# Forgetting attention by query tile, with the output projection of each tile between the units of the next

## The chip, the cores and the metric

One core of a Trainium2 chip runs the whole program once. The metric is the device time of that run in microseconds (us). The core has a matrix engine (PE, with PEld for its weight loads), a vector engine (DVE), a scalar engine (ACT), GpSimd (POOL), and DMA queues that SP and POOL issue to. PE runs at one of two clocks, 1.2 or 2.4 GHz; the profile shows the granted clock as a share of the full one, so 0.50 is 1.2 GHz and 1.00 is 2.4 GHz.

## The reference, cut to what matters

The program is a chain of two transformer blocks on 512 tokens of width 1024, in fp32. The second block puts 16 meta tokens ahead of the tokens and runs two mixers on the same input: an mLSTM (output `y_m`, width 512) and forgetting attention (`y_f`, 8 heads of 64). One projection follows, and then a mixture of experts ("peer").

```python
qh = _rmsnorm(heads(q), g_q); kh = _rmsnorm(heads(k), g_k)
c = cumsum(log_sigmoid(f_pre))                      # per head
logits = einsum('bhtd,bhsd->bhts', qh, kh) * scale + c[t] - c[s]
p = softmax(where(s <= t, logits, -inf))
y_f = einsum('bhts,bhsd->bhtd', p, vh)
...
h_res = h_res + concatenate([y_m, y_f], axis=-1) @ w_out      # 1024 x 1024
h_res = h_res[:, N_META:]
h_res = h_res + _peer(_rmsnorm(h_res, norm_ffn), ...)
```

## The kernel before, in words

`mixers` runs the second block's mixers as stages. The one that the change rewrites is `stage_forgetting_attention`. Its work is cut into 32 units, a unit being one head `h` of one query tile `i` of 128 tokens (four tiles). Units go head by head: the four tiles of head 0, then those of head 1, and so on. For a unit with `i+1` key tiles and the 16 meta keys:

- PE computes `scores` (L2395, two matmuls of half the width each: 72, 136, 200 or 264 columns for tiles 0 to 3), three units ahead.
- DVE forms `logits` (L2480, two instructions), masks the last 128 columns (L2486), takes the row maximum (L2490) and negates it (L2494).
- ACT takes the exponentials and their sum (L2445), two units ahead.
- PE transposes the weights 128 columns at a time (`turn`, L2405 into the first of two PSUM banks, L2412 into the second), with one small transpose for the meta keys. ACT (L2452, L2453) and DVE (L2501) copy them to SBUF.
- PE multiplies them with the values (`mix`, L2424): `i+1` matmuls of 128 rows and one of 16.
- DVE inverts the sum (L2515) and scales the result into `y` (L2525).

Each engine's program is written out by hand in loops over the units; semaphores alone tie them together. Two further jobs sit between the units on DVE. `keys.scale` (L2343 reciprocal, L2345) normalises the keys of a pair of heads for half the columns; there are eight, the first two ahead of the units. `MlstmOut.advance` (L2270 to L2295) normalises the mLSTM output in nine steps, five of them on 128x2048 elements, with one square on ACT (L2257) and one root on POOL (L2261, waiting on DVE's L2285). Ahead of the units PE runs eight 128x512 matmuls whose result is never read (`WARM`, L2431).

The next stage, `stage_proj_turned` "o2", starts when attention is over. It transposes `y` (L1265), splits activations (L1289, L1294, L1306) and weights (L404 and L416 on ACT, L433 and L440 on POOL, L421 on DVE) into a high and a low fp32r part, and forms each product as three fp32r passes (L162, L163, L164, 64 matmuls of 128x512 each). DVE adds the result to the residual (L1316). The weights come through a ring of two raw 1 MB buffers (L350): two chunks are ordered long before, the other two and the first two of `peer_query` during the stage. After it a norm begins (L231, L278, transposes L268) and then the peer's query matmuls (L2620).

Of the kernel before, what the change touches and what calls it, by code (L numbers as in the profile page):

```python
# [24 lines left out]
P = 128  # L25
# [2210 lines left out]
class MlstmOut:  # L2236
# [27 lines left out]
    def advance(self, dve, k):  # L2264
# [24 lines left out]
        elif k == 7:  # L2289
            dve.wait_ge(self.step, 5)  # L2290
            dve.wait_ge(self.loaded, 16)
            nc.vector.tensor_tensor(ym, ym, self.gb[:, :].unsqueeze(1).to_broadcast([P, TT, HM * DM]), ALU.mult).then_inc(self.step, 1)
        else:
            dve.wait_ge(self.step, 6)
            nc.vector.tensor_tensor(ym, ym, self.so[:, :, :], ALU.mult)  # L2295


class KeyScale:
# [5 lines left out]
    def __init__(self, nc, core, ctx, k_t, ps):  # L2304
# [6 lines left out]
        self.part = lambda u: k_t[:, u // 2, u % 2 * HALF2:(u % 2 + 1) * HALF2]  # L2311
# [36 lines left out]
WARM = 8  # L2348
OUT_FROM, OUT_EVERY = 5, 3
KEYS_AT = {1: 2, 3: 3, 8: 4, 10: 5, 16: 6, 18: 7}  # L2350


def stage_forgetting_attention(nc, core, qk, v, rq, negc, y, beside):
# [4 lines left out]
    (scored, biased, step, shifted, expd, turned_a, turned_b, act_taken, dve_taken, mixed, weighted) = map(sem, (  # L2358
        "scored", "biased", "step", "shifted", "expd", "turned_a", "turned_b", "scalar_taken", "vector_taken", "mixed", "weighted"))
    ident = core.c[:, C_IDENT:C_IDENT + P]  # L2360
    U = [(h, i) for h in range(HF) for i in range(TT)]
    nb = lambda u: sum(1 for w in range(u + 1) if U[w][1] >= 2)
    with core.stage() as ctx:
        lg = sb(nc, ctx, "fa_lg", [P, 2, T2])
        pt = sb(nc, ctx, "fa_pt", [P, 2, 5, P])
        sm = sb(nc, ctx, "fa_sm", [P, 3, 4])
        sc = [banks(nc, ctx, f"fa_sc{e}", 2) for e in range(2)]
        tp = banks(nc, ctx, "fa_tp", 2)
        po = banks(nc, ctx, "fa_po", 2)
        out = MlstmOut(nc, core, ctx, *beside)  # L2370
        inverted = stage_head_scale(nc, core, "hf", qk[:, 0:4, META:], 4, [i * P for i in range(TT)], rq[:, :, :], tp[0])
        keys = KeyScale(nc, core, ctx, qk[:, 4:8, :], [po[0], po[1], tp[1]])
        block = core.open_block(ctx)
        width = lambda i: META + P * (i + 1)
        col = lambda u, k: sm[:, u % 3, k:k + 1]

        @block.sync
        def _(sp):
            out.load(sp)

        @block.gpsimd
        def _(pool):
            out.root(pool)

        @block.tensor
        def _(pe):
            def scores(u):
                h, i = U[u]
                if i == 0 and h % 2 == 0:
                    pe.wait_ge(keys.scaled, h + 2)  # L2390
                half, hw = slice(64 * (h % 2), 64 * (h % 2) + 64), width(i) // 2
                if u >= 2:
                    pe.wait_ge(biased, u - 1)
# [3 lines left out]
                last.then_inc(scored, 1)  # L2397
            def turn(u):
                h, i = U[u]
                pe.wait_ge(expd, u + 1)  # L2400
                if u:
                    pe.wait_ge(act_taken, u)
# [12 lines left out]
            def mix(u):  # L2415
                h, i = U[u]
                if u >= 2:
                    pe.wait_ge(weighted, u - 1)
                pe.wait_ge(act_taken, u + 1)
                if i >= 2:  # L2420
                    pe.wait_ge(dve_taken, nb(u))
# [8 lines left out]
            for n in range(WARM):  # L2430
                nc.tensor.matmul(po[n % 2][:, :], ident, core.e[:, C_LEVEL:C_LEVEL + 512], start=True, stop=True)  # L2431
            turn(0)
            for u in range(len(U)):
                if u + 3 < len(U):
                    scores(u + 3)
                if u + 1 < len(U):
                    turn(u + 1)
                mix(u)

        @block.scalar  # L2440
        def _(act):
            def exp(u):
                i = U[u][1]
                act.wait_ge(shifted, u + 1)
                nc.scalar.activation(lg[:, u % 2, 0:width(i)], lg[:, u % 2, 0:width(i)], ACT.Exp, bias=col(u, 1), accum_out=col(u, 2)).then_inc(expd, 1)  # L2445

            def take(u):
                act.wait_ge(turned_a, u + 1)
                if u >= 2:
                    act.wait_ge(mixed, u - 1)  # L2450
                n = min(2, U[u][1] + 1)
                nc.scalar.activation(pt[0:META, u % 2, 0, :], tp[0][0:META, 0:P], ACT.Copy)  # L2452
                nc.scalar.activation(pt[:, u % 2, 1:1 + n, :], tp[0][:, P:P + n * P].rearrange("p (j t) -> p j t", t=P), ACT.Copy).then_inc(act_taken, 1)  # L2453
# [4 lines left out]
            for u in range(len(U)):  # L2458
# [4 lines left out]
                if u == OUT_FROM + 3 * OUT_EVERY + 1:  # L2463
                    out.square(act)

        @block.vector
        def _(dve):
            own = Marks(dve, step)

            def logits(u):  # L2470
# [3 lines left out]
                if u >= 2:  # L2474
                    dve.wait_ge(turned_a, u - 1)
# [859 lines left out]
```

## Time and profile before

| what | value |
|---|---|
| median of 3 runs | 3031.1 us (3027.63 to 3033.08) |
| profiled execution: span (the only time of its own that the profile gives) | 3143.4 us |
| mean granted PE clock | 0.864 |
| PE, DVE, ACT, POOL busy | 80, 58, 31, 37 % |
| attention and projection stages, 1514.3 to 1716.3 us | 202.0 us |

The span is that of one execution with the profiler on; the median is that of executions without it. Shares are means over the whole span. The 202.0 us run from the first logits of the attention to the end of the projection's last add, and they fall on stretches of either clock.

### The profile page before, as it was taken

How to read it: one execution, taken by the hardware profiler on the slowest of the kernel's cores; microseconds unless marked ns; L12 is line 12 of the kernel's file. 1: busy time of each engine (PE TensorE's matmuls, PEld its weight loads, DVE VectorE, ACT ScalarE, POOL GpSimd, SP SyncE). 2: the span in 40 equal slices, each digit the busy share in tenths (PEclk: the TensorE clock that was granted, in tenths of full speed). 3: DMA queues.
4: the chain of work that ended last, by engine and by line, in shares of the span. 5: the costliest groups of instructions: out<-in, count | busy, mean ns of one | idle time of the engine just before them, and what ended most of it. 6: DMA issues, size and time to landing. Idle time of an engine off the chain costs nothing. (4 is left out here: it accounts for less than half of the span.)

```text
span 3143.4 us, 31729 instructions
## 1 busy us (share of the span) xinstructions
PE 2513.9 (80%) x10649; PEld 1759.3 (56%) x10649; DVE 1811.6 (58%) x3538; ACT 976.6 (31%) x2413; POOL 1153.0 (37%) x1001
## 2 busy tenths in 40 slices
PE   6998998898999888999998799976001337999995
PEld 5667888776867777986676544432001235444442
DVE  5664333543212841613562779887877779555555
ACT  4532333223122532423322233332003777111111
POOL 0003233432422123000002266655666643555554
PEclk9999998999998989899658899988555558999998
DMA  3221000222322012221002699998999875999998
GB/s 124 81 68 41 14 14 16 81 82 68 107 70 91 1 41 68 82 81 55 4 1 87 244 363 360 328 354 323 349 375 367 333 287 192 405 402 396 397 398 316
DMA packets 215791, 586.63 MB, mean 187 GB/s; under 512 B 21968, under 2 KB 75632, under 8 KB 215376
## 3 DMA queue, kind: packets, MB, share of 16 engines
q0 software_dynamic: 110592, 402.70, 34.1%
q1 hardware_dynamic: 105040, 181.94, 16.7%
q8 instruction: 84, 1.38, 0.2%
q14 instruction: 75, 0.61, 0.1%
HBM read 582.38 MB, written 2.20 MB: 186 GB/s over the span
## 5 line engine op out<-in xcount | busy, mean ns | idle before, releaser
L2902 POOL DMA_INDIRECT expert_weights<-in_peer_u,expert_ids x384 | 371.6, 968 | 207.2 <-issue 108.1
L3187 PE MATMUL ex_lone<-expert_weights,ex_diag 128*128 128x512 f32 x512 | 246.7, 636 | 65.1 <-ACT ex_diag L3059 47.2
L2962 DVE CUSTOM_DVE_ANT_0 expert_weights<-expert_weights,ex_lone 128x1024 f32<-128x1024 f32 x244 | 282.3, 1217 | 25.2 <-issue 25.2
L3217 PE MATMUL qu_qp<-weights_raw,expert_weights 128*128 128x512 f32 x512 | 244.9, 600 | 7.4 <-DMA weights_raw<-in_peer_v 6.3
L3217 PE MATMUL qu_sp<-weights_raw,expert_weights 128*128 128x512 f32 x512 | 240.6, 592 | 0.0
L3048 ACT ACTIVATE ex_small<-expert_dots 128x1 f32<-128x1 f32 x256 | 51.1, 200 | 558.8 <-DVE expert_dots L2962 496.2
L3187 PEld LDWEIGHTS ex_lone<-expert_weights,ex_diag 128*128 128x128 f32 x512 | 102.2, 204 | 198.7 <-issue 194.8
L2902 POOL DMA_INDIRECT expert_weights<-in_peer_v,expert_ids x128 | 125.6, 981 | 138.4 <-PE ex_lone L3187 74.0
L3217 PEld LDWEIGHTS qu_qp<-weights_raw,expert_weights 128*128 128x128 f32 x512 | 92.1, 189 | 142.8 <-issue 74.9
L3217 PEld LDWEIGHTS qu_sp<-weights_raw,expert_weights 128*128 128x128 f32 x512 | 97.3, 190 | 122.5 <-issue 122.5
L2962 DVE CUSTOM_DVE_ANT_0 expert_weights<-expert_weights,ex_build 128x1024 f32<-128x1024 f32 x122 | 142.0, 1217 | 32.0 <-ACT ex_build L3112 14.2
L3210 PE MATMUL ex_build<-ex_hots 128*128 128x128 f32 x344 | 75.4, 389 | 94.1 <-ACT ex_hots L3101 54.0
L3201 PE MATMUL ex_build<-consts,expert_keys 128*128 128x128 f32 x4 | 1.4, 449 | 182.4 <-DVE expert_gates L2974 182.4
L2962 DVE CUSTOM_DVE_ANT_0 xn<-xn 128x1024 f32<-128x1024 f32 x64 | 78.5, 1226 | 98.2 <-DMA xn<-in_peer_u,expert_ids 98.1
L976 POOL TENSOR_TENSOR dc_em<-dc_dec,early_consts 128x512 f32<-128x512 f32 x8 | 11.2, 1416 | 329.6 <-ACT dc_dec L941 329.6
L3210 PEld LDWEIGHTS ex_build<-ex_hots 128*128 128x128 f32 x344 | 64.8, 281 | 104.4 <-ACT ex_hots L3101 61.4
L2902 POOL DMA_INDIRECT x_sb<-in_peer_v,expert_ids x64 | 64.7, 1012 | 126.7 <-DVE x_sb L2993 116.8
L162 PE MATMUL pd_ps<-h_t_hi,pd_w_hi 128*128 128x512 f32 x256 | 104.7, 409 | 4.3 <-DVE pd_w_lo L421 4.3
L3201 PEld LDWEIGHTS ex_build<-consts,expert_keys 128*128 128x128 f32 x4 | 0.6, 204 | 183.5 <-DVE expert_gates L2974 183.5
L164 PE MATMUL pd_ps<-h_t_hi,pd_w_lo 128*128 128x512 f32 x256 | 102.4, 400 | 0.0
L163 PE MATMUL pd_ps<-h_t_lo,pd_w_hi 128*128 128x512 f32 x256 | 101.4, 396 | 0.0
L2902 POOL DMA_INDIRECT xn<-in_peer_u,expert_ids x64 | 85.0, 1328 | 19.5 <-issue 19.5
(541 smaller groups left out, 6642.0 us busy)
## 6 DMA issues: line engine op xcount, KB each, us to landing
weights_raw<-in_peer_v SPq DMA_DIRECT2D x128, 512.0 KB
weights_raw<-in_a_w_in SPq DMA_DIRECT2D x24, 1024.0 KB
weights_raw<-in_b_w_in SPq DMA_DIRECT2D x16, 1024.0 KB
weights_raw<-in_w_in SPq DMA_DIRECT2D x14, 1024.0 KB
weights_raw<-in_peer_query SPq DMA_DIRECT2D x11, 1024.0 KB
weights_raw<-in_a_w_out SPq DMA_DIRECT2D x8, 1024.0 KB
weights_raw<-in_b_w_out SPq DMA_DIRECT2D x8, 1024.0 KB
expert_weights<-in_peer_u,expert_ids POOLq DMA_INDIRECT x384
```

The source lines that it names most:

```text
L162: nc.tensor.matmul(out, lhs[0], rhs[0], start=start, stop=False)
L163: nc.tensor.matmul(out, lhs[0], rhs[1], start=False, stop=False)
L164: return nc.tensor.matmul(out, lhs[1], rhs[0], start=False, stop=stop)
L976: nc.gpsimd.tensor_tensor(w4(em[j][:, :]), w4(dec[j][:, :]), core.e[:, C_LE:C_LE + P].unsqueeze(1).to_broadcast([P, TT, P]), ALU.mult).the ...
L2902: nc.gpsimd.indirect_dma_start(out=row, out_offset=None, in_=table, in_offset=bass.IndirectOffsetOnAxis(ap=ids[:, tile, s:s + 1], axis=0)) ...
L2962: nc.vector.tensor_tensor_reduce(u, u, row, 1.0, 0.0, ALU.mult, ALU.add, dot[:, tile % 2, s:s + 1]).then_inc(dotted, 1)
L3048: then(nc.scalar.activation(small[:, 0, at:at + 1], dot[:, tile % 2, s:s + 1], ACT.Gelu))
L3187: last = nc.tensor.matmul(acc[FIRST][half][:, :], diag[:, s % DIAGS, :], v_row(FIRST, s)[:, half * 512:(half + 1) * 512], start=False, sto ...
L3201: last = nc.tensor.transpose(build_ps[at % 2][:, n * P:(n + 1) * P], src, ident)
L3210: last = nc.tensor.matmul(build_ps[at % 2][:, t * P:(t + 1) * P], hot(g, 1)[:, t, :], hot(g, 0)[:, t, :], start=True, stop=True)
L3217: last = nc.tensor.matmul(acc[tile][half][:, :], w_t[:, k, b, :], v_block(b)[:, half * 512:(half + 1) * 512], start=False, stop=b == BLOCK ...
```

## The change

The units go tile by tile: all eight heads of tile 0, then of tile 1. When a tile's eight units are mixed, its rows of `y` are complete, and their output projection is done between the units of the next tile by a new class `TileOut`: two groups of four transposes (`turn_half`, L2379 in the changed kernel), four pieces of four plain fp32 128x512 matmuls (`piece`, L2395), two adds to the residual (L2401). The last tile's projection comes behind its units. There is no o2 stage any more; all weight chunks are read anew for every tile, 16 chunks of 1 MB through the two raw buffers, each ordered when the piece two before it is done. The transposed activations lie in the mLSTM's dead `mqk` tensor.

The 16 meta keys of a tile's eight heads are gathered by POOL, transposed once (L2440) and multiplied once as a 128x512 matmul against a block-diagonal of the meta values (`mix_meta`, L2538). Sums are inverted and applied once per tile (`invert` L2649, `weigh` L2654). ACT copies all transposes; one PSUM bank serves them all. The eight matmuls `WARM` are gone. `keys.scale` and the mLSTM steps move to the first eleven units. In the changed kernel scores are L2510, turns L2521, mixes L2532, logits L2631.

```diff
-        self.part = lambda u: k_t[:, u // 2, u % 2 * HALF2:(u % 2 + 1) * HALF2]
+        self.part = lambda u: k_t[:, u % 4, u // 4 * HALF2:(u // 4 + 1) * HALF2]
...
-WARM = 8
-OUT_FROM, OUT_EVERY = 5, 3
-KEYS_AT = {1: 2, 3: 3, 8: 4, 10: 5, 16: 6, 18: 7}
-
-
-def stage_forgetting_attention(nc, core, qk, v, rq, negc, y, beside):
+OUT_FROM, OUT_EVERY = 1, 1
+Y_AT, PIECES_AT, ADDS_AT = (2, 3), (3, 4, 6, 7), (5, 8)
+KEYS_AT = {0: 2, 2: 3, 4: 4, 6: 5, 8: 6, 10: 7}
...
+class TileOut:
...
+    def loads(self, sp):
+        for q in range(2, self.w.chunks):
+            sp.wait_ge(self.pieced, q - 1)
+            self.ring.order(sp, self.w, q, q % 2)
+        for b in range(2):
+            sp.wait_ge(self.pieced, self.w.chunks - 1 + b)
+            self.ring.order(sp, self.following, b, b)
...
+    def piece(self, pe, t, c):
+        g, part = divmod(c, 2)
+        q = 4 * t + c
+        pe.wait_ge(self.ring.loaded[q % 2], 16 * (self.base + q // 2) + 16)
+        if part == 0 and (t or g):
+            pe.wait_ge(self.added, 2 * t + g if t < TT - 1 else 2 * t)
+        w = self.w.shaped(self.ring.raw[q % 2])
+        for k in range(4):
+            last = self.nc.tensor.matmul(self.banks_of(t, g)[:, :], self.turned[:, 4 * part + k, :], w[:, k, :], start=(part == 0 and k == 0), stop=(part == 1 and k == 3))
+        last.then_inc(self.pieced, 1)
...
+    def add(self, dve, t, g):
+        dve.wait_ge(self.pieced, 4 * t + 2 * g + 2)
+        x = self.core.x[:, t, g * 512:(g + 1) * 512]
+        self.nc.vector.tensor_tensor(x, x, self.banks_of(t, g)[:, :], ALU.add).then_inc(self.added, 1)
...
+class MetaKeys:
...
+    def spread_values(self, pe, bank):
+        pe.wait_ge(self.copied, 1)
+        self.nc.tensor.matmul(bank[:, :], self.copies[:, :, :].rearrange("m h k -> m (h k)"), self.v[0:META, 0, :], start=True, stop=True).then_inc(self.spread, 1)
...
+    def gather(self, pool, i, h, exps):
+        self.nc.gpsimd.tensor_copy(self.exps[:, i % 2, h, :], exps).then_inc(self.gathered, 1)
...
+    def turn(self, pe, i, to):
+        pe.wait_ge(self.gathered, HF * (i + 1))
+        self.nc.tensor.transpose(to, self.exps[:, i % 2, :, :].rearrange("p h m -> p (h m)"), self.core.c[:, C_IDENT:C_IDENT + P]).then_inc(self.turned, 1)
...
-    U = [(h, i) for h in range(HF) for i in range(TT)]
-    nb = lambda u: sum(1 for w in range(u + 1) if U[w][1] >= 2)
+    U = [(h, i) for i in range(TT) for h in range(HF)]
...
+            meta.copy_identity(pool)
+            for u, (h, i) in enumerate(U):
+                pool.wait_ge(expd, u + 1)
+                if h == 0 and i >= 2:
+                    pool.wait_ge(meta.turned, i - 1)
+                meta.gather(pool, i, h, lg[:, u % 2, 0:META])
+                if u == OUT_FROM + 5 * OUT_EVERY:
+                    out.root(pool)
...
-                for j in range(min(3, i + 2)):
-                    rows, c, _t = S_TILES[j]
-                    last = nc.tensor.transpose(tp[0][0:rows, j * P:(j + 1) * P], lg[:, u % 2, c:c + rows], ident)
-                last.then_inc(turned_a, 1)
-                if i >= 2:
-                    if nb(u) > 1:
-                        pe.wait_ge(dve_taken, nb(u) - 1)
-                    for j in range(3, i + 2):
-                        rows, c, _t = S_TILES[j]
-                        last = nc.tensor.transpose(tp[1][:, (j - 3) * P:(j - 2) * P], lg[:, u % 2, c:c + rows], ident)
-                    last.then_inc(turned_b, 1)
+                    pe.wait_ge(taken, turns_before(u))
+                for j in range(1, i + 2):
+                    _rows, c, _t = S_TILES[j]
+                    last = nc.tensor.transpose(tp[:, (j - 1) * P:j * P], lg[:, u % 2, c:c + P], ident)
+                last.then_inc(turned, 1)
...
-                for j in range(i + 2):
-                    rows, c, _t = S_TILES[j]
-                    last = nc.tensor.matmul(po[u % 2][:, 0:DF], pt[0:rows, u % 2, j, :], v[0:rows, j, h * DF:(h + 1) * DF], start=(j == 0), stop=(j == i + 1))
+                if h == 0 and i >= 1:
+                    pe.wait_ge(meta.kept, i)
+                if h == 0 and i >= 2:
+                    pe.wait_ge(weighted, i - 1)
+                pe.wait_ge(taken, turns_before(u) + 1)
+                for j in range(1, i + 2):
+                    last = nc.tensor.matmul(po[i % 2][:, h * DF:(h + 1) * DF], pt[:, u % 2, j - 1, :], v[:, j, h * DF:(h + 1) * DF],
+                                            start=(h == 0 and j == 1), stop=False, skip_group_check=True)
...
+            def mix_meta(i):
+                pe.wait_ge(meta.kept, i + 1)
+                nc.tensor.matmul(po[i % 2][:, :], meta.exps_t[:, :], meta.values, start=False, stop=True, skip_group_check=True).then_inc(tiled, 1)
...
-            for n in range(WARM):
-                nc.tensor.matmul(po[n % 2][:, :], ident, core.e[:, C_LEVEL:C_LEVEL + 512], start=True, stop=True)
             turn(0)
             for u in range(len(U)):
                 if u + 3 < len(U):
                     scores(u + 3)
                 if u + 1 < len(U):
                     turn(u + 1)
+                    if last_of_tile(u + 1):
+                        i = U[u + 1][1]
+                        if i >= 1:
+                            pe.wait_ge(weighted, i)
+                        meta.turn(pe, i, meta_turned(i))
                 mix(u)
+                if last_of_tile(u):
+                    mix_meta(U[u][1])
+                if u in halves_at:
+                    turn_half(*halves_at[u])
+                if u in pieces_at:
+                    piece(*pieces_at[u])
+            for half in range(2):
+                turn_half(TT - 1, half)
+            for c in range(4):
+                piece(TT - 1, c)
...
-                dve.wait_ge(expd, u + 1)
-                inverse = own.mark(nc.vector.reciprocal(col(u, 3), col(u, 2)))
-                if u + 1 < len(U):
-                    take(u + 1)
-                own.after(inverse)
-                dve.wait_ge(mixed, u + 1)
+                if h == 0 and i >= 1:
...
-                nc.vector.tensor_scalar(y[:, i, HM * DM + h * DF:HM * DM + (h + 1) * DF], po[u % 2][:, 0:DF], col(u, 3), None, ALU.mult).then_inc(weighted, 1)
+                if u in adds_at:
+                    proj.add(dve, *adds_at[u])
+            weigh(TT - 1, invert(TT - 1))
+            proj.add(dve, TT - 2, 1)
+            for g in range(2):
+                proj.add(dve, TT - 1, g)
...
-                stage_forgetting_attention(nc, core, fqk, vf, rq, negc, y, (nd, emcol[:, :, :], so, a["m_out_norm_2"], y))
-        stage_proj_turned(nc, core, "o2", y, add_to_x(nc, core))
+                stage_forgetting_attention(nc, core, fqk, vf, rq, negc, y, (nd, emcol[:, :, :], so, a["m_out_norm_2"], y), mqk)
...
-        Weights(a["w_out_2"], KD, groups=wide(0, 2)), Weights(a["peer_query"], KD, 0, 8),
+        Weights(a["w_out_2"], KD, groups=wide(0, 2) * TT), Weights(a["peer_query"], KD, 0, 8),
```

Three places in the order of instructions follow; names are output <- inputs. On PE before, a few units from the beginning of the attention (`fa_sc` are scores, `fa_tp` the transposes, `fa_po` the mixed values):

```order
L2424 MATMUL fa_po<-vf,fa_pt 128x64 x2
L2395 MATMUL fa_sc<-fqk_t 128x72 x2
L2405 MATMUL fa_tp<-consts,fa_lg 16x128
L2405 MATMUL fa_tp<-consts,fa_lg 128x128 x2
L2412 MATMUL fa_tp<-consts,fa_lg 128x128
L2424 MATMUL fa_po<-vf,fa_pt 128x64 x3
L2395 MATMUL fa_sc<-fqk_t 128x136 x2
L2405 MATMUL fa_tp<-consts,fa_lg 16x128
L2405 MATMUL fa_tp<-consts,fa_lg 128x128 x2
```

In the changed kernel, three units of tile 1 (units 10 to 12), with the first two pieces of tile 0's projection (`fa_oa` is the accumulator, `mqk_t` the transposed `y`):

```order
L2521 MATMUL fa_tp<-consts,fa_lg 128x128 x2
L2532 MATMUL fa_po<-vf,fa_pt 128x64 x2
L2379 MATMUL fa_tp<-consts,y 128x128 x4
L2510 MATMUL fa_sc<-fqk_t 128x136 x2
L2521 MATMUL fa_tp<-consts,fa_lg 128x128 x2
L2532 MATMUL fa_po<-vf,fa_pt 128x64 x2
L2379 MATMUL fa_tp<-consts,y 128x128 x4
L2395 MATMUL fa_oa<-weights_raw,mqk_t 128x512 x4
L2510 MATMUL fa_sc<-fqk_t 128x136 x2
L2521 MATMUL fa_tp<-consts,fa_lg 128x128 x2
L2532 MATMUL fa_po<-vf,fa_pt 128x64 x2
L2395 MATMUL fa_oa<-weights_raw,mqk_t 128x512 x4
```

The unit keeps its three steps but loses the 16-row transpose and one matmul; eight transposes of `y` and the pieces of four 128x512 matmuls come between units.

On DVE before, a stretch of the first units:

```order
L2480 SCALAR_TENSOR_TENSOR fa_lg<-fa_sc,rq,negc 128x264 x2
L2486 TENSOR_TENSOR fa_lg<-fa_lg,early_consts 128x128
L2490 TENSOR_REDUCE fa_sm<-fa_lg 128x1
L2494 TENSOR_SCALAR fa_sm<-fa_sm 128x1
L2515 RECIPROCAL fa_sm<-fa_sm 128x1
L2501 COPY fa_pt<-fa_tp 128x128
L2343 RECIPROCAL ks_rt<-ks_rt 128x264
L2345 SCALAR_TENSOR_TENSOR fqk_t<-fqk_t,ks_g,ks_rt 128x264
L2525 TENSOR_SCALAR y<-fa_po,fa_sm 128x64
```

In the changed kernel the same engine at units 1 to 3 of tile 0 (`mo_r` belongs to the mLSTM output, `ks_rt` and `fqk_t` to the key scaling):

```order
L2631 SCALAR_TENSOR_TENSOR fa_lg<-fa_sc,rq,negc 128x72 x2
L2637 TENSOR_TENSOR fa_lg<-fa_lg,early_consts 128x128
L2641 TENSOR_REDUCE fa_sm<-fa_lg 128x1
L2645 TENSOR_SCALAR fa_sm<-fa_sm 128x1
L2273 TENSOR_TENSOR mo_r<-mo_r,em_col 128x16
L2343 RECIPROCAL ks_rt<-ks_rt 128x264
L2345 SCALAR_TENSOR_TENSOR fqk_t<-fqk_t,ks_g,ks_rt 128x264
L2631 SCALAR_TENSOR_TENSOR fa_lg<-fa_sc,rq,negc 128x72 x2
L2637 TENSOR_TENSOR fa_lg<-fa_lg,early_consts 128x128
L2641 TENSOR_REDUCE fa_sm<-fa_lg 128x1
L2645 TENSOR_SCALAR fa_sm<-fa_sm 128x1
```

The reciprocal, the scaling and the copies per unit are gone, and after every unit's logits stands a step of the mLSTM output or of the key scaling, or both.

On SP, which orders the DMA transfers, before, from the attention to the peer's first weights:

```order
L2253 DMA mo_gain<-in_m_out_norm 128x512
L136 UNCONDITIONAL_BRANCH
L1251 UNCONDITIONAL_BRANCH
L350 DMA weights_raw<-in_w_out 128x4x512 x2
L350 DMA weights_raw<-in_peer_query 128x8x256 x2
```

and in the changed kernel:

```order
L2253 DMA mo_gain<-in_m_out_norm 128x512
L350 DMA weights_raw<-in_w_out 128x4x512 x14
L350 DMA weights_raw<-in_peer_query 128x8x256 x2
L136 UNCONDITIONAL_BRANCH
L2975 UNCONDITIONAL_BRANCH
```

The two ordered ahead of the attention stand in front of both pieces; two chunks behind a stage boundary become fourteen inside the stage, and the peer's first two follow them without a boundary.

## Rows read from the trace of the kernel before

**Rows 1.** Stretches of attention and projection: us, each engine's busy time, granted clock, DMA.

```profile
1514.30:1522.30 8.00, 7.93 (x24) 3.92 (x23) 2.65 (x10) 2.37 (x5) 0.00 (x0) 1.00 0.00 0
1522.30:1527.80 5.50, 5.02 (x29) 3.43 (x27) 4.07 (x14) 1.56 (x6) 0.00 (x0) 1.00 0.00 0
1527.80:1656.30 128.50, 122.86 (x427) 93.94 (x426) 83.32 (x240) 33.39 (x119) 2.91 (x1) 0.50 0.00 1
...
1684.90:1716.30 31.40, 30.60 (x135) 24.96 (x133) 5.50 (x8) 1.92 (x1) 4.78 (x2) 1.00 0.22 67
```

**Rows 2.** Groups by line from 1514 to 1657: busy, mean ns, idle before, releaser.

```profile
L2343 DVE RECIPROCAL ks_rt<-ks_rt 128x264 f32<-128x264 f32 x6 | 10.8, 1802 | 6.6 <-issue 4.8 <-PE fa_po L2424 1.7
...
L2431 PE MATMUL fa_po<-early_consts,consts 128*128 128x512 f32 x16 | 7.1, 599 | 0.0
...
L2261 POOL TENSOR_TENSOR mo_r<-mo_r,consts 128x16 f32<-128x16 f32 x1 | 2.9, 2907 | 121.3 <-DVE mo_r L2285 121.3
...
L2279 DVE TENSOR_TENSOR y<-nd,mo_r 128x2048 f32<-128x2048 f32 x1 | 2.3, 2293 | 1.7 <-PE fa_po L2424 1.7
```

**Rows 3.** Waits from 1522 to 1656: us in total, times, longest.

```profile
ACT fa_lg L2445 <- DVE fa_sm L2494: 92.3, 29, 6.2
...
PE fa_tp L2405 <- ACT fa_pt L2453: 5.6, 6, 1.4
```

**Rows 4.** PE in order of time, first units: start us, us.

```profile
1523.06 1.15 PE L2395 MATMUL fa_sc<-fqk_t 64*128 64x264 f32 x4
1524.14 0.49 PE L2405 MATMUL fa_tp<-consts,fa_lg 128*16 128x128 f32 x3
1524.57 0.80 PE L2424 MATMUL fa_po<-vf,fa_pt 16*128 16x64 f32 x4
1525.30 0.66 PE L2395 MATMUL fa_sc<-fqk_t 64*128 64x72 f32 x4
...
1526.96 1.02 PE L2424 MATMUL fa_po<-vf,fa_pt 16*128 16x64 f32 x6
```

**Rows 5.** PE in order of time, later units.

```profile
1593.68 1.13 PE L2395 MATMUL fa_sc<-fqk_t 64*128 64x72 f32 x4
...
1607.76 2.12 PE L2395 MATMUL fa_sc<-fqk_t 64*128 64x264 f32 x4
```

**Rows 6.** DVE in order of time, the first two units.

```profile
1514.36 0.49 DVE L2480 SCALAR_TENSOR_TENSOR fa_lg<-fa_sc,rq,negc 128x72 f32<-128x72 f32 x2 [1.64 <-PE fa_sc L2395]
...
1515.62 0.62 DVE L2480 SCALAR_TENSOR_TENSOR fa_lg<-fa_sc,rq,negc 128x136 f32<-128x136 f32 x2
...
1517.07 0.15 DVE L2494 TENSOR_SCALAR fa_sm<-fa_sm 128x1 f32<-128x1 f32 x1
```

**Rows 7.** DVE in order of time, one key scaling.

```profile
1593.85 1.80 DVE L2343 RECIPROCAL ks_rt<-ks_rt 128x264 f32<-128x264 f32 x1 [1.87 <-issue]
1595.68 0.49 DVE L2345 SCALAR_TENSOR_TENSOR fqk_t<-fqk_t,ks_g,ks_rt 128x264 f32<-128x264 f32 x1
```

**Rows 8.** Groups by line of the projection stage, 1656 to 1717.

```profile
L162 PE MATMUL o_ps<-o_w_hi,o_h_hi 128*128 128x512 f32 x64 | 26.6, 416 | 7.2 <-POOL o_w_lo L433 7.2
...
L1316 DVE TENSOR_TENSOR x_sb<-x_sb,o_ps 128x512 f32<-128x512 f32 x8 | 5.5, 688 | 36.0 <-PE o_ps L164 36.0
...
L1289 ACT ACTIVATE o_h_hi<-o_tp 128x512 fp32r<-128x512 f32 x4 | 2.4, 598 | 0.5 <-PE o_tp L1265 0.5
```

**Rows 9.** Window attention of the block before, as Rows 1.

```profile
1060.00:1100.00 40.00, 34.65 (x290) 30.30 (x288) 34.98 (x73) 23.72 (x86) 7.63 (x19) 1.00 0.01 1
```

**Rows 10.** The norm behind the projection, as Rows 1; PE runs only its transposes.

```profile
1721.70:1725.50 3.80, 3.77 (x18) 3.77 (x19) 2.13 (x4) 3.10 (x3) 0.34 (x1) 0.50 1.07 372
1725.50:1727.50 2.00, 1.92 (x16) 1.68 (x14) 1.99 (x4) 0.00 (x0) 0.00 (x0) 0.92 0.20 76
```

**Rows 11.** SP's weight transfers, then the stretch of the first one as Rows 1.

```profile
1662.28 18.54 SPq L350 DMA_DIRECT2D weights_raw<-in_w_out  x2
...
1663.30:1667.00 3.70, 3.70 (x22) 3.16 (x21) 0.69 (x1) 0.60 (x1) 0.00 (x0) 1.00 0.85 288
```

More of the change, by code:

```diff
@@ L2367, in stage_forgetting_attention @@
         sc = [banks(nc, ctx, f"fa_sc{e}", 2) for e in range(2)]
-        tp = banks(nc, ctx, "fa_tp", 2)
+        tp = banks(nc, ctx, "fa_tp", 1)[0]
+        oa = banks(nc, ctx, "fa_oa", 1)[0]
         po = banks(nc, ctx, "fa_po", 2)
         out = MlstmOut(nc, core, ctx, *beside)
-        inverted = stage_head_scale(nc, core, "hf", qk[:, 0:4, META:], 4, [i * P for i in range(TT)], rq[:, :, :], tp[0])
-        keys = KeyScale(nc, core, ctx, qk[:, 4:8, :], [po[0], po[1], tp[1]])
+        meta = MetaKeys(nc, core, ctx, v)
@@ L2373, in stage_forgetting_attention @@
+        inverted = stage_head_scale(nc, core, "hf", qk[:, 0:4, META:], 4, [i * P for i in range(TT)], rq[:, :, :], tp)
+        keys = KeyScale(nc, core, ctx, qk[:, 4:8, :], [po[0], po[1], oa])
+        proj = TileOut(nc, core, y, spare, lambda t, g: sc[0][0] if t == TT - 1 and g else oa, weighted, out.finished)
         block = core.open_block(ctx)
@@ L2375, in stage_forgetting_attention @@
         col = lambda u, k: sm[:, u % 3, k:k + 1]
+        meta_turned = lambda i: po[(i + 1) % 2][:, 3 * P:4 * P]
+        halves_at = {HF * (t + 1) + at: (t, half) for t in range(TT - 1) for half, at in enumerate(Y_AT)}
+        pieces_at = {HF * (t + 1) + at: (t, c) for t in range(TT - 1) for c, at in enumerate(PIECES_AT)}
+        adds_at = {HF * (t + 1) + at: (t, g) for t in range(TT - 1) for g, at in enumerate(ADDS_AT)}
+        halves_through = lambda u: sum(1 for at in halves_at if at <= u)
+        turns_before = lambda u: u + halves_through(u - 2)
+        turns_before_half = lambda t, half: HF * (t + 1) + Y_AT[half] + 2 + 2 * t + half if t < TT - 1 else len(U) + 2 * t + half
         @block.sync
@@ L2379, in _ @@
             out.load(sp)
+            proj.loads(sp)
         @block.gpsimd
         def _(pool):
-            out.root(pool)
+            meta.copy_identity(pool)
[6 more added lines that the diff above has]
+                    out.root(pool)
         @block.tensor
@@ L2388, in scores @@
                 h, i = U[u]
-                if i == 0 and h % 2 == 0:
-                    pe.wait_ge(keys.scaled, h + 2)
+                if i < 2 and h % 2 == 0:
+                    pe.wait_ge(keys.scaled, 4 * i + h // 2 + 1)
                 half, hw = slice(64 * (h % 2), 64 * (h % 2) + 64), width(i) // 2
+                if u == 1:
+                    pe.wait_ge(meta.placed, 1)
                 if u >= 2:
@@ new lines, in mix, with turn_half, piece @@
+                last.then_inc(mixed, 1)
+            def mix_meta(i):
+                pe.wait_ge(meta.kept, i + 1)
+                nc.tensor.matmul(po[i % 2][:, :], meta.exps_t[:, :], meta.values, start=False, stop=True, skip_group_check=True).then_inc(tiled, 1)
+            def turn_half(t, half):
+                pe.wait_ge(taken, turns_before_half(t, half))
+                proj.turn(pe, t, half, tp).then_inc(turned, 1)
+            def piece(t, c):
+                if c < 2:
+                    pe.wait_ge(taken, turns_before_half(t, c) + 1)
+                elif (t, c) == (TT - 1, 2):
+                    pe.wait_ge(biased, len(U) - 1)
+                proj.piece(pe, t, c)
@@ L2426, in _ @@
+            meta.spread_values(pe, sc[1][1])
             keys.sums(pe)
@@ L2462, in _ @@
                     take(u + 1)
-                if u == OUT_FROM + 3 * OUT_EVERY + 1:
+                    if last_of_tile(u + 1):
+                        i = U[u + 1][1]
+                        if i:
+                            act.wait_ge(tiled, i)
+                        meta.keep(act, i, meta_turned(i))
+                if u == OUT_FROM + 3 * OUT_EVERY:
                     out.square(act)
+                if u in halves_at:
+                    keep_half(*halves_at[u])
+            for half in range(2):
+                keep_half(TT - 1, half)
         @block.vector
@@ L2508, in _ @@
                 shift(u, top(u, causal(u)))
-            take(0)
             for u, (h, i) in enumerate(U):
```

100 lines of the change are left out of this document (73 added, 27 removed).

## The prediction

> **What bounds the kernel now.** I read the clock by stretches first, since PE runs at two speeds. The attention and the projection take 202.0 us together, from 1514.3 to 1716.3 [rows 1], and everything behind them starts from their end, so the change is worth what these 202.0 us become. In the long stretch from 1527.8 to 1656.3 PE is busy for 122.86 of 128.50 us, 96 %, at a granted clock of 0.50, while DVE is busy for 83.32. PE at 1.2 GHz is the bound of the attention. The waits agree: ACT waits 92.3 us for the maxima that DVE forms from PE's scores, and PE loses 5.6 us in six places to ACT's copies [rows 3]. In the last stretch of the projection PE is 30.60 of 31.40 us busy at 1.00. The same kind of units ran at 1.00 in window attention, where PE was only 34.65 of 40 us busy [rows 9]. So two things count: how much work PE has, and at which clock it does it.
>
> **The work that goes, comes and moves.** An fp32 matmul makes two records (eight matmuls of `WARM` are x16), a transpose one. Eight 128x512 matmuls take 7.1 us at full clock [rows 2], 0.89 each; a piece of four is 3.6. The projection becomes 16 pieces, 57 us at full clock, instead of three passes of 64 matmuls (26.6, 25.9 and 25.7 us of overlapping records, the first line being [rows 8]) with their splits and waits: the groups' PE time is hardly less. The saving can only come from work beside it and from the clock.
>
> A unit at full clock, by start times in [rows 4]: scores of 264 columns 1.08 us, of 72 columns 0.66, so about 0.80 and 0.94 for 136 and 200; three transposes 0.43, that is 0.14 each; a mix of two 0.73, and 0.22 more for each further matmul (1.02 against 0.80). Without the meta transpose and matmul, a unit of tile 0 to 3 takes 1.3, 1.81, 2.31 and 2.81 us. At 0.50 the scores take 1.13 against 0.66 and 2.12 against 1.15 [rows 4, 5], about 1.8 times.
>
> *Front: up to the first piece, behind unit 11.* Here DVE leads. A unit costs it 1.26 us in tile 0 and 1.53 in tile 1 [rows 6]; a key scaling 2.32 [rows 7]; a wide mLSTM step 2.29 [rows 2]. Before, these ran beneath 128 us of PE; now all lie in eleven units. First two logits, exponential and first turn 2.9; then 6 x 1.26 + 5 x 1.53 + 6 x 2.32 + 5 x 2.29 = 40.6, small steps 0.9, the first `weigh` 0.9. POOL's root takes 2.9 [rows 2] and stands between two of POOL's gathers; logits two units later wait for the gather, of which I charge 0.9 (0 if DVE is late anyway, 2.9 if not). `spread_values`, a 512-column matmul ahead of the key sums, charged 1.0 (0.9 at full clock, 1.8 at half, partly hidden). PE then runs up from the last key scaling to the piece: scores, turn, mix and half, 3.8. Sum 51.0. PE has about 2.2 us of work per unit here even at half clock, under DVE's 3.5, so its clock is unimportant in this part.
>
> *First piece.* 3.6 at full clock, 7.1 at half; I take 6.0, nearer to half, because the stretch ahead of it leaves PE idle.
>
> *Rest of tile 1.* Four units 7.2, wider scores of the next tile 0.4, three pieces 10.7, meta transpose and its 512-column matmul 1.0: 19.3.
>
> *Tile 2.* Eight units 18.5, wider scores 0.4, four pieces 14.2, eight transposes of `y` 1.1, meta 1.0, and 0.7 for the one PSUM bank, which ACT must empty (0.60 for 128x512 [rows 8]) before the next turn: 35.9. DVE has about 1.9 us per unit here, less than PE.
>
> *Tile 3.* Eight units 22.5, less three scores that have no successor 3.2, the rest as before 17.0: 36.3.
>
> *Tail.* Last `weigh`, transposes and copies 2.0, four pieces 14.2, last add 0.7 [rows 8]. Chunks: one of 1 MB is there 4.7 us after its order (1662.28 to 1667.00 [rows 11]). Between units an order stands two units and a piece ahead of its use, over 7 us, and is hidden. In the tail only one piece of 3.6 lies between, so the last two pieces wait about 2.0 in all (0 to 4). Sum 18.9.
>
> *Stalls of PE between units.* Nothing at all is one bound; window attention's 13 % [rows 9] on some 51 us of units is the other, 7. I take 2.5, nearer to the attention's own 4 % idle [rows 1].
>
> Behind the stage the peer's first two chunks are now ordered after the last two pieces. Its norm needs 11.2 us (1716.3 to 1727.5 [rows 10]), longer than two landings of 4.7, so I charge nothing; uncovered it would be 2. `WARM`'s 7.1 us go, together with the whole stage boundary; both are already in the sum, since it is built from nothing.
>
> Total 51.0 + 6.0 + 19.3 + 35.9 + 36.3 + 18.9 + 2.5 = 169.9 us in place of 202.0: 32.1 less. The profiled execution had a span of 3143.4 us, 112 above the median of the runs; I take the difference to be the same in both, as the stage holds computation only: 3031.1 - 32 = 2999 us (and a span near 3111).
>
> **What the clock does is the step on which all rests.** The sum takes 1.00 from the first piece on. For it: window attention held 1.00 for 40 us at 87 % busy, with the same three steps to a unit [rows 9]. Against it: the clock fell to 0.50 at 1527.8, five us after `WARM`, and stayed there under a PE that was 96 % busy [rows 1]. What differs is that the pieces of 128x512 come four to a tile. Transposes make up a fifth of a unit (0.42 of 2.31). The profile has a stretch of transposes alone: 18 of them at 0.50, and the 16 records behind them at 0.92 [rows 10]; so in this kernel they did lift the clock. The Trainium skill, page "TensorE: Matmul & The Clock Gate", section "Part 4: PE-mode transpose", says that the clock does not engage for transpose mode, as it does not count as busy in the same way. By that rule the stretches of units would sink to 0.50, and the time would be that of the first rival, 3015; the trace disagrees with it in the stretch just named.
>
> **The rivals.**
>
> *The clock sinks in the four units between two bursts of pieces.* In tiles 2 and 3 four units run without a piece. At 1.8 times they cost 4 x 2.31 x 0.8 = 7.4 and 4 x 2.81 x 0.8 = 9.0 more: 3015 us. For: the fall at 1527.8. Against: window attention has no pieces at all and kept 1.00. In the same page of the Trainium skill, section "A second HAM failure mode: psum-queue depth-cycling", a kernel that cycles through PSUM banks is said to idle briefly between groups of matmuls and to swing between the clocks. The trace agrees with such a swing here (0.50 and 1.00 alternate [rows 1]).
>
> *The other side: the clock stays at 0.50 to the end.* Then the 107.7 us of PE work from the rest of tile 1 on become 194, the first piece 7.1, and the stage 257: 55 more than now, 3086 us. For: the present attention. Against: the pieces are the same matmuls that ran at 1.00 in `WARM` and in the projection. It decides as soon as 37 % of the work behind the front runs at half clock (32.1 of the 87 us between the two cases).
>
> *PE and ACT in lockstep over the one bank.* With one bank for all transposes PE may wait for ACT at every unit: 5.6 us in six places [rows 3] is 0.93 each, over 24 units 22 in place of the 2.5: 3019 us. For: two banks become one. Against: PE has scores and a mix between two turns, 1.5 us and more, and ACT's copy takes up to 0.60.
>
> *The front runs better.* No stalls (2.5), first piece at full clock (2.4), PE's run-up beneath DVE (3.8), no wait for POOL (0.9): 9.6 less, 2989 us.
>
> **How the numbers follow.** Forecast 0.53, sinking clock 0.17, half clock throughout 0.09, lockstep 0.11, better front 0.10. The forecast's own bounds are 2993 (no stalls, no load waits, root hidden) to 3007 (stalls 7, peer loads 2, piece 0 at half). For 8 in 10 the range must take in the sinking clock and most of the lockstep case on one side and half of the better front on the other: 2985 to 3024. A measurement of this kernel can tell about 0.2 %, 6 us, from no change, so faster is below 3025 and slower above 3037. Faster: forecast, better front, most of the sinking clock and half of the lockstep, 0.83. Same: the rest of those two, 0.08. Slower: 0.09.
>
> **What the profile after would show.** First logits to last add in about 170 us, without any ACT or POOL split of `w_out`. In the first 50 us DVE over 90 % busy and PE partly idle. From the first piece on a granted clock near 1.00, pieces of 3.6 us, units of tile 2 and 3 near 2.3 and 2.8 between them; in the last two pieces a short wait for DMA, in the others none. A clock of 0.50 between the bursts would show the first rival, at the bursts too the second; PE waits for ACT's copies at nearly every unit the third. The forecast is wrong above all if the clock does not come or does not stay, or if DVE's front is not the sum of its instructions.

## The result and the profile after

The changed kernel takes 2983.1 us (median of 4 runs, 2976.4 to 2985.9) beside 3029.4 us before in the same series: a ratio of 0.9846, interval 0.9831 to 0.9860. That is 46 us faster, where I had forecast 32, and two us below my range.

The stage from the first logits to the last add is 155.4 us long instead of 202.0 [rows 1]. The stretches below are those of the prediction's parts: front, first piece, rest of tile 1, tile 2, tile 3, tail (start:end, us, then PE, PEld, DVE, ACT, POOL busy, granted clock, DMA share, GB/s).

```profile
1508.86:1557.62 48.76, 30.15 (x113) 23.83 (x114) 44.85 (x97) 14.68 (x45) 9.73 (x15) 0.54 0.00 1
1557.62:1562.39 4.77, 4.77 (x9) 1.78 (x8) 0.21 (x2) 1.10 (x3) 0.20 (x1) 0.74 0.00 0
1562.39:1580.26 17.87, 17.87 (x69) 9.90 (x69) 8.28 (x23) 4.47 (x13) 0.87 (x4) 1.00 0.52 177
1580.26:1613.45 33.19, 32.61 (x149) 20.32 (x148) 17.19 (x44) 11.03 (x27) 1.58 (x8) 1.00 0.37 127
1613.45:1645.75 32.30, 32.02 (x157) 20.95 (x157) 12.38 (x29) 9.34 (x20) 0.99 (x5) 1.00 0.38 130
1645.75:1664.25 18.50, 15.53 (x41) 6.50 (x39) 2.06 (x3) 1.19 (x2) 0.00 (x0) 1.00 0.68 223
```

In the front DVE is 92 % busy and the clock mostly 0.50. The clock rises within the first piece (0.74 on average there); behind it the clock is 1.00 and PE 98 to 100 % busy up to the tail. The 128 us that PE filled at 0.50 [rows 1] are gone. The 16 pieces take 3.6 us each, the first 4.8, and 58 us in all, as much as the whole projection stage before (60). So the projection as such brought nothing; the rest of the stage, with the transposes of `y` in it, fell from 142 us to 97.

PE in order of time shows units of tile 2 and 3 and a piece (start us, us):

```profile
1580.26 0.94 PE L2510 MATMUL fa_sc<-fqk_t 64*128 64x200 f32 x4
1581.13 0.55 PE L2521 MATMUL fa_tp<-consts,fa_lg 128*128 128x128 f32 x3
1581.52 0.78 PE L2532 MATMUL fa_po<-vf,fa_pt 128*128 128x64 f32 x6
1582.22 0.94 PE L2510 MATMUL fa_sc<-fqk_t 64*128 64x200 f32 x4
...
1613.45 1.16 PE L2510 MATMUL fa_sc<-fqk_t 64*128 64x264 f32 x4
1614.54 0.66 PE L2521 MATMUL fa_tp<-consts,fa_lg 128*128 128x128 f32 x4
1615.03 1.00 PE L2532 MATMUL fa_po<-vf,fa_pt 128*128 128x64 f32 x8
1615.97 1.15 PE L2510 MATMUL fa_sc<-fqk_t 64*128 64x264 f32 x4
...
1624.85 3.60 PE L2395 MATMUL fa_oa<-weights_raw,mqk_t 128*128 128x512 f32 x8
```

From one unit's scores to the next are 1.96 us in tile 2 and 2.52 in tile 3; I had 2.31 and 2.81. A mix of three full matmuls takes 0.70 us by start times; I had 0.95, read from a mix of the kernel before of which one matmul had 16 rows [rows 4].

### The profile page after: what moved, and what is told of

The parts are those of the page before. It is cut to its first block and busy times, and to the rows that moved or that the text cites. A ratio compares the mean times of both kernels' runs of the same rounds, so it can differ in the third digit from the quotient of the medians.

```text
span 2980.7 us, 31274 instructions
## 1 busy us (share of the span) xinstructions
PE 2441.3 (82%) x10487; PEld 1689.2 (57%) x10487; DVE 1802.4 (60%) x3458; ACT 968.1 (32%) x2378; POOL 1133.5 (38%) x1029
## 5 line engine op out<-in xcount | busy, mean ns | idle before, releaser
L3116 DVE CUSTOM_DVE_ANT_0 expert_weights<-expert_weights,ex_lone 128x1024 f32<-128x1024 f32 x244 | 290.2, 1220 | 8.9 <-DMA expert_weights<-in_peer_u,expert_ids 3.3
L3341 PE MATMUL ex_lone<-expert_weights,ex_diag 128*128 128x512 f32 x512 | 237.2, 619 | 38.1 <-ACT ex_diag L3213 38.1
L990 POOL TENSOR_TENSOR dc_lv<-dc_at,early_consts 128x512 f32<-128x512 f32 x56 | 73.3, 1335 | 49.0 <-PE dc_pa L885 40.6
```

The costliest lines, as they stand in the source:

```text
L990: nc.gpsimd.tensor_tensor(w4(lv[j][:, n % 2 * T:n % 2 * T + T]), w4(at[j][:, :]), core.e[:, lo:lo + P].unsqueeze(1).to_broadcast([P, TT, P ...
L3116: nc.vector.tensor_tensor_reduce(u, u, row, 1.0, 0.0, ALU.mult, ALU.add, dot[:, tile % 2, s:s + 1]).then_inc(dotted, 1)
L3341: last = nc.tensor.matmul(acc[FIRST][half][:, :], diag[:, s % DIAGS, :], v_row(FIRST, s)[:, half * 512:(half + 1) * 512], start=False, sto ...
```

## The experiments

Two questions were open: what sets the clock, and why my sum was 14.5 us too long. A "stage" below is again the time from the first logits to the last add of the profiled execution; a number with an interval is the ratio of the times to the kernel before, measured beside it.

**The kernel before again.** 

> The kernel before once more, to have a profiled execution near its own median, since the first one had a span of 3143.4 us, 112 above the median of the runs. If the 112 us lay behind the stage (the experts), the stage from the first logits to the last add is again near 202 us and the part behind it shrinks from 1427 to about 1317 us, as in the changed kernel. If they lay partly in the stage, the stage is shorter than 202 us by some of them, and the gain of the change was smaller than the two first profiles say.

Its span was 3035.7 us. First logits at 1514.17, last add to 1716.06: 201.9 us. What the first profile had too much lay behind the stage (1427.2 us there, now 1319.6, in the changed kernel 1316.5), so the gain of 46 is the stage's.

**All pieces behind the last unit.**

```diff
+        halves_at = {}
+        pieces_at = {}
+        adds_at = {}
...
+            for t in range(TT):
+                for half in range(2):
+                    turn_half(t, half)
+                for c in range(4):
+                    piece(t, c)
```

ACT's copies and DVE's adds move behind the units in the same way.

> The changed kernel with all 16 pieces, their transposes and adds behind the last unit instead of between the units. Theory (the pieces between the units hold the clock at 1.00): the units of tiles 1 to 3 run at 0.50, at some 2.6, 3.7 and 4.7 us each instead of 1.3, 2.0 and 2.5; with a tail of about 76 us, bound by its loads at 4.7 us a chunk, the stage is about 200 us and the time near 3028 us. Rival (the units hold the clock by themselves, now that the 16-row matmul and transpose of each unit are gone): the clock rises to 1.00 without pieces, units cost as in the changed kernel, the stage is about 166 us and the time near 2994 us.

Measured: 0.9907 of before (0.9876 to 0.9937), 3002.9 us, with runs spread from 2989 to 3025; the profiled one, the slowest, had a stage of 184.8 us. Its stretches are units of tiles 1 and 2 and then of tile 3:

```profile
1567.10:1610.70 43.60, 43.60 (x143) 33.36 (x142) 22.18 (x62) 14.08 (x36) 2.16 (x11) 0.50 0.00 1
1612.00:1623.00 11.00, 11.00 (x74) 9.06 (x73) 8.35 (x21) 5.04 (x11) 0.59 (x3) 1.00 0.00 1
```

Neither was right. Without pieces the clock stayed at 0.50 for 92 us (tile 2's units take 3.6 us), as the theory said; but it rose at 1611, just behind a 512-column `mix_meta`, and tile 3's units then kept it with no piece near them. The other four executions took 2989 to 3006 us at a mean granted clock of 0.890 to 0.893, against 0.882 in the profiled one: in them it probably rose earlier. So the clock can rise without a piece; whether pieces are needed to keep it was open.

**The same with eight idle matmuls behind unit 11.**

```diff
+                if u == 11:
+                    for _n in range(8):
+                        nc.tensor.matmul(oa[:, :], ident, core.e[:, C_LEVEL:C_LEVEL + 512], start=True, stop=True)
```

> The kernel with all pieces behind the last unit, and eight idle 128x512 matmuls behind unit 11, where the changed kernel has its first piece. Theory (dense 512-column matmuls lift the clock, and the lean units then keep it by themselves): the clock is 1.00 from unit 12 to the end with no piece between the units; units of tiles 1, 2 and 3 take 1.3, 2.0 and 2.5 us; the stage is about 17 us shorter than the 184.8 us without the idle matmuls. Rival (the pieces between the units are needed to keep it): the clock falls back to 0.50 within a few units, as before after its idle matmuls, and the stage is as long or some 5 us longer.

The clock went to 1.00 at 1565.9, within the burst, and stayed to the end of the stage. The burst, and the units of tiles 1 to 3 behind it:

```profile
1565.60:1572.00 6.40, 6.40 (x16) 2.76 (x15) 0.00 (x0) 0.00 (x0) 0.19 (x1) 0.98 0.00 0
1572.00:1588.00 16.00, 15.87 (x100) 12.71 (x99) 13.90 (x41) 7.98 (x23) 1.54 (x7) 1.00 0.01 2
1588.00:1600.00 12.00, 12.00 (x73) 9.09 (x72) 10.56 (x27) 6.31 (x16) 0.99 (x5) 1.00 0.00 1
1600.00:1615.00 15.00, 13.58 (x97) 11.55 (x96) 9.22 (x23) 7.32 (x17) 0.98 (x5) 1.00 0.00 1
```

The stage is 172.1 us, 12.7 shorter. In the order by tile, units without the 16-row work keep the clock by themselves once it is up, and one burst lifted it. That a burst is needed is not shown: the whole time, 0.9896 (0.9867 to 0.9925), cannot be told from that without the burst, of which the profiled execution was the slowest.

The stage is still 16.7 us longer than the changed kernel's, at the same clock. In its tail PE waits 6.9 us ahead of pieces, most of it for chunks by the profile, and 2.8 us for the copies of the turned `y`; in the changed kernel's tail it waits 1.6 and 0.7. Between the units the loads and copies of the projection are hidden, though not its matmuls.

**The 16-row matmul put back.**

```diff
+                nc.tensor.matmul(po[i % 2][:, h * DF:(h + 1) * DF], pt[0:META, u % 2, 0, :], meta.zero[0:META, :],
+                                 start=(h == 0), stop=False, skip_group_check=True)
...
```

> The changed kernel with one more matmul of 16 rows at the head of every mix, against values that are zero, so that a unit has the matmul back that the change took from it (the transpose stays away). Theory (the 16-row matmul cost about 0.5 us a unit at full clock, not the 0.22 that I took off; this is most of what my sum was too long): from the first piece on, 21 units that PE bounds become 0.4 to 0.5 us longer each, the stage 8 to 11 us longer than the 155.4 us of the changed kernel, the time near 2992 us. Rival (a matmul in the mix costs 0.22 whatever its rows; the sum was too long for another reason): 21 x 0.22, the stage 5 us longer, the time near 2988 us.

Measured: 0.9895 (0.9849 to 0.9941), 3002.7 us, stage 173.6 us. A unit of tile 3 at full clock (first line to last, 3.06 us instead of 2.52), then the stretch in which the clock sank:

```profile
1632.91 1.15 PE L2514 MATMUL fa_sc<-fqk_t 64*128 64x264 f32 x4
1633.99 0.66 PE L2525 MATMUL fa_tp<-consts,fa_lg 128*128 128x128 f32 x4
1634.58 0.43 PE L2535 MATMUL fa_po<-mk_zero,fa_pt 16*128 16x64 f32 x2
1634.94 1.10 PE L2538 MATMUL fa_po<-vf,fa_pt 128*128 128x64 f32 x8
1635.97 1.16 PE L2514 MATMUL fa_sc<-fqk_t 64*128 64x264 f32 x4
```

```profile
1567.20:1594.50 27.30, 27.30 (x109) 15.52 (x108) 11.29 (x31) 6.06 (x17) 0.99 (x5) 0.99 0.47 153
1594.50:1608.20 13.70, 13.70 (x47) 10.02 (x46) 4.81 (x14) 4.11 (x10) 0.59 (x3) 0.51 0.01 3
1608.20:1687.70 79.50, 76.50 (x305) 43.21 (x303) 23.80 (x55) 15.98 (x35) 1.77 (x9) 1.00 0.43 145
```

The 16-row matmul costs 0.54 us a unit, more than the theory's 0.4 to 0.5. And with it the clock falls in tile 2's units between two bursts, though PE waited for nothing ahead of the fall; tile 3's units kept 1.00. So my first rival, which did not come in the changed kernel, comes in part as soon as the 16-row matmuls are back. One of the four executions took 2983.8 us at a mean clock of 0.892, so it may not come every time.

**The same with 128 rows** (`pt[:, u % 2, 0, :]`, `meta.zero[:, :]`).

> The same with a matmul of 128 rows in place of the 16-row one. Theory and rival agree here: 0.22 us a unit, the stage about 5 us longer than 155.4 us, the time near 2988 us. If it costs as much as the 16-row matmul, the number of rows is not the cause, but the first place in the mix.

Measured: 0.9842 (0.9812 to 0.9871), 2981.3 us, stage 158.8 us, 3.4 longer. A tile 2 unit takes 2.19 us, 0.23 more, and the clock stays:

```profile
1580.24 0.94 PE L2514 MATMUL fa_sc<-fqk_t 64*128 64x200 f32 x4
1581.12 0.55 PE L2525 MATMUL fa_tp<-consts,fa_lg 128*128 128x128 f32 x3
1581.50 0.33 PE L2535 MATMUL fa_po<-mk_zero,fa_pt 128*128 128x64 f32 x2
1581.67 0.83 PE L2538 MATMUL fa_po<-vf,fa_pt 128*128 128x64 f32 x6
1582.43 0.94 PE L2514 MATMUL fa_sc<-fqk_t 64*128 64x200 f32 x4
```

```profile
1558.70:1666.50 107.80, 104.62 (x458) 62.98 (x456) 39.91 (x99) 26.12 (x62) 3.45 (x17) 1.00 0.44 145
```

So the price, and in these two executions the clock too, go with the 16 rows, not with one matmul more or its place.

**The kernel before without the 16-row work** (the meta keys are left out of the weighted sum).

```diff
-                for j in range(i + 2):
+                for j in range(1, i + 2):
...
```

This is the mix; the 16-row transpose and ACT's copy of it go likewise.

> The kernel before without the 16-row transpose, its copy and the 16-row matmul of each unit (the meta keys are left out of the weighted sum, and nothing takes their place). Theory (only dense pieces lift the clock): the attention stays at 0.50, each of the 32 units loses about 0.8 us, so some 26 us less than before: near 3005 us. Rival (the 16-row work is what kept the clock low): the clock is 1.00 in the attention, PE falls to about 2 us a unit, DVE with some 85 us becomes the bound, and the time is near 2985 us or below.

Measured: 0.9894 (0.9860 to 0.9927), 2997.2 us, stage 175.5 us. The attention stays at 0.50:

```profile
1520.00:1625.80 105.80, 95.63 (x351) 79.56 (x352) 85.01 (x242) 31.59 (x94) 4.43 (x3) 0.50 0.00 1
```

That is 26 us less in the stage, 0.8 a unit, as the theory said. So more than half of the changed kernel's 46 us can be had at 0.50, by leaving out the 16-row work alone; this run puts nothing in its place.

**The same with eight idle matmuls ahead of unit 20's mix** (the matmul of the burst above, into `po[u % 2]`).

> The kernel before without the 16-row work of the units (the meta keys are left out of the weighted sum), and with eight idle 128x512 matmuls ahead of the mix of unit 20, where DVE has no key scalings left; the units go head by head. Theory (a dense burst lifts the clock, and lean units keep it, in whatever order they go): the clock is 1.00 from unit 20 to the end of the attention, whose 12 last units then take about 2 us each in place of 3.3, so that the time is some 8 us below the 2997 us without the burst. Rival (the order by tile is needed): the clock falls back to 0.50 within a few units, and the time is the same or up to 5 us longer.

Measured: 0.9948 (0.9929 to 0.9966), 3013.7 us, stage 181.7 us, 6.2 longer than without the burst. The theory fell here: the clock was 1.00 for ten us and sank.

```profile
1596.40:1606.60 10.20, 8.55 (x32) 4.75 (x31) 3.51 (x14) 1.09 (x3) 2.91 (x1) 0.99 0.00 0
1606.60:1640.80 34.20, 29.96 (x116) 25.59 (x117) 24.84 (x68) 10.14 (x30) 0.67 (x1) 0.50 0.00 1
```

```profile
1606.61 0.41 PE L2405 MATMUL fa_tp<-consts,fa_lg 128*128 128x128 f32 x2 [1.66 <-ACT fa_pt L2455]
```

Just ahead of the fall PE waited 1.66 us for ACT's copy (the bracket gives the wait and what ended it), as later units also do (1.11, 0.81, 1.29 us). I take it that head by head a narrow unit has too little PE work to cover a wide one's softmax; neither this nor that the waits are the cause was tried by itself.

**The kernel before with four idle 128x512 matmuls ahead of every second mix** (`if u % 2`, into the same bank).

> The kernel before with four idle 128x512 matmuls, the size of a piece, ahead of every second mix; all else as before. Theory: the bursts hold the clock at 1.00 through the attention; 32 units of about 2.4 us and 16 bursts of 3.6 make some 135 us instead of 141, so the time is within 10 us of before although 57 us of idle matmuls are added. Rival (the clock is set by the units): the attention stays at 0.50, the bursts cost 7.1 us each, and the time is some 110 us longer, near 3140 us.

Measured: 1.0061 (1.0041 to 1.0081), 3048.6 us: 18 longer, outside the theory's 10 but far nearer to it than to the rival's 110. The clock swings, 0.97 in the longest stretch, 0.52 in others:

```profile
1543.70:1550.50 6.80, 5.14 (x11) 2.55 (x11) 3.04 (x11) 2.39 (x8) 0.00 (x0) 0.52 0.00 0
1550.50:1608.60 58.10, 55.48 (x250) 34.68 (x249) 36.46 (x105) 14.54 (x49) 0.00 (x0) 0.97 0.00 1
```

**Four key scalings out of the front.**

```diff
-KEYS_AT = {0: 2, 2: 3, 4: 4, 6: 5, 8: 6, 10: 7}
+KEYS_AT = {0: 2, 2: 3, 11: 4, 13: 5, 15: 6, 17: 7}
...
```

`KEYS_AT` says behind which unit which key scaling stands; the keys are also split at column 272.

> The changed kernel with the keys split at column 272 instead of 264, so that tiles 0 and 1 need the first part alone, and the four scalings of the second part moved from units 4 to 10 to units 11 to 17, where PE is the bound. If the front is DVE's sum, as my prediction had it: 4 x 2.3 us leave it, the first piece starts some 39 to 41 us after the first logits instead of 48.8, and the time is near 2975 us. Rival (PE at 0.50 takes over the front, with about 2 us a unit of tile 0 and 2.6 of tile 1): the front shrinks by 4 us or less, the time near 2980 us.

Measured: 0.9842 (0.9815 to 0.9868), 2981.6 us. The first piece starts 44.9 us after the first logits, 3.9 sooner: the rival's size. But in these 44.9 us DVE was busy for 38.4 and PE for 26.8, so neither led alone, and the rival's reason is not shown. The clock then sank from 1583.7 to 1593.9, so the stage is 158.0 us. It fell while PE waited for ACT's copy, in a kernel whose units have no 16-row matmul:

```profile
1584.83 1.12 PE L2381 MATMUL fa_tp<-consts,y 128*128 128x128 f32 x4 [2.57 <-ACT fa_pt L2594]
```

At the same place the changed kernel waited 0.58 us and kept 1.00.

**A version on these grounds, and the changed kernel beside it.**

```diff
-Y_AT, PIECES_AT, ADDS_AT = (2, 3), (3, 4, 6, 7), (5, 8)
+Y_AT, PIECES_AT, ADDS_AT = (1, 2), (2, 4, 6, 7), (5, 8)
...
```

These are the units of the next tile behind which transposes, pieces and adds stand. The version also has the key scalings of the run before, and POOL multiplies the gain into the gate.

> The changed kernel once more, to stand beside the next one on the same chip. The time is near 2983 us again, the ratio to before 0.983 to 0.986, and the clock is 1.00 from the first piece to the end of the stage; if it sinks between two bursts in this execution, the stage is longer than 155.4 us by 4 to 10 us.

> A version that the runs so far point to: the changed kernel with the keys split at column 272 and four scalings moved to units 11 to 17, the multiplication of the mLSTM output by its gain taken from DVE (POOL multiplies the gate by the gain ahead of the units), and the pieces one unit earlier and further apart (units 2, 4, 6, 7 of the next tile), so that two units, and no longer four, lie between two bursts. If DVE's sum sets the front: 9.3 + 2.3 us leave it, and the first piece starts some 37 us after the first logits in place of 48.8; with the clock at 1.00 from there on the stage is about 145 us and the time near 2972 us. If PE at 0.50 sets the front, the first piece starts after some 42 us, the stage is about 150 us, the time near 2978 us. If the clock sinks in tile 2, nothing is gained over the changed kernel.

> The last version (keys split at 272, gain on POOL, pieces at units 2, 4, 6, 7) with POOL's root one unit later, behind the gather of unit 7, and DVE's two remaining mLSTM steps in units 8 and 9, because there DVE stood 3.27 us for that gather. If that wait was on the path, the first piece starts 1.5 to 3 us earlier than 39.3 us after the first logits, the stage is 147 to 149 us in place of 150.3, and the time near 2977 us, with a ratio to before near 0.982. Rival (PE at 0.50 or ACT sets the front by now): no change, 2980 us.

The changed kernel: 0.9844 (0.9824 to 0.9864), stage 154.9 us. The version: 0.9829 (0.9814 to 0.9844), 2980.1 us, first piece after 39.3 us, stage 150.3 us. With the root later: 0.9839 (0.9825 to 0.9852), first piece after 38.8 us, half a microsecond sooner where 1.5 to 3 were expected if DVE's wait was on the path; stage 149.0. In both, the clock sank once more in tile 2, for some 3.5 us, behind a wait of PE of 1.34 us for ACT's copy. The stage is 5 to 6 us shorter in the profile; the whole time cannot be told from the changed kernel's.

## Why the prediction was wrong

The failed step is the price of a unit: I took 0.22 us off for the 16-row matmul, the price of a 128-row one, where putting it back cost 0.54. Over the 20 units behind the first piece that is 6.4 of the 14.5 us; counted by the mixes themselves (0.70 us where I had 0.95, 0.94 where I had 1.17) it is about 5. My own rows held the right price: a mix of one 16-row and one full matmul took 0.73 us, and a further full matmul 0.22, which leaves 0.51 for the 16-row one [rows 4].

Of the mechanism, three parts came as forecast: DVE fills the front, the projection's matmuls cost what they did, and the clock comes and stays. The reason that I gave for the clock did not hold (see *Clock* below).

| part | predicted | measured |
|---|---|---|
| front | 51.0 | 48.8 |
| first piece | 6.0 | 4.8 |
| rest of tile 1, tile 2, tile 3 | 19.3, 35.9, 36.3 | 17.9, 33.2, 32.3 |
| tail | 18.9 | 18.5 |
| stalls | 2.5 | in the parts |
| sum | 169.9 | 155.4 |

- *Stalls and the single bank:* charged with 2.5 and twice 0.7; PE idles for 0.6 and 0.3 us in tiles 2 and 3. The lockstep rival did not come.
- *Front:* DVE's loop over the units with its wait for POOL, 43.3 in the sum, took 42.7; the wait was 1.03 of them. Too much were the 1.0 for `spread_values`, which lies ahead of the first logits, and some tenths for the first turn and the run-up.
- *First piece:* 4.8 us, nearer to full clock than I took it.
- *Loads:* one wait of 1.6 us in the tail, 2.0 charged, none between units. The peer's loads cost nothing (1316.5 against 1319.6 us behind the stage).
- *Clock:* 1.00 behind the first piece, as forecast, but in part by luck. I put it down to the pieces, and to the units of window attention, which kept 1.00 [rows 9]. With all 16 of them in place the clock fell in tile 2 as soon as the 16-row matmul was back (0.51), and with none between the units it stayed at 1.00 through three tiles; what let it stay, as far as these executions show, is that the units lost the matmul that I had priced as a small saving. Why the clock stays at 0.50 head by head even without the 16-row work is open. The page "TensorE: Matmul & The Clock Gate" of the Trainium skill, section "Part 4: PE-mode transpose", on transposes that do not engage the clock, changed nothing here: the units kept 1.00 with a fifth of their time in transposes. The swing of its section "A second HAM failure mode: psum-queue depth-cycling" agrees with the runs with bursts in the kernel before (0.52 and 0.97) and with the 16-row matmul (0.51 and 1.00 in turn); the short idle times that this section of the Trainium skill gives for it do not show in the latter, where PE was busy for 27.30 of 27.30 us ahead of the fall.
- *Range:* the sum's bounds held stalls and loads, but no bound for the unit, which I had taken as read.

## What to carry to other kernels

When a trace shows an instruction only in a mix of two shapes, bound the price of each shape apart before taking one off: the small one may be the dearer. Where PE's clock halves, look at what PE did just ahead of the fall, and put single instructions back or take them out: here one small matmul a unit made the difference in one order of the units, and in the other order the clock stayed low without it. A forecast of the clock that comes true does not show that its reason was right. Of a kernel whose runs are spread, one profile is one case: see from the other runs' clocks whether they did the same. A gain in a stage is read there: 5 us in a stage of 155 could not be seen in a whole of 2980.

## What the runs showed of the hardware

Put at the head of a unit's mix, a matmul of 16 rows with 64 columns cost PE 0.54 us at full clock, the same with 128 rows 0.23. With the first the clock sank to 0.51 among units that kept 1.00 without it, though PE was by its records busy for 27.30 of 27.30 us ahead of the fall and for 13.70 of 13.70 behind it: a busy PE is not a sign of the full clock. In kernels without that matmul the clock fell behind waits of PE of 2.57, 1.66 and 1.34 us.
